# RWKV recurrence in a decoder layer: three dependent products a chunk replaced by one product with matrices folded for the whole unit

### What is the reference?

```python
def wkv_scan(r, w, k, v, a, b, s0):
    """S_t = S_{t-1} diag(w_t) + (S_{t-1} a_t) b_t^T + v_t k_t^T ; y_t = S_t r_t."""
    def step(s, inp):
        r_t, w_t, k_t, v_t, a_t, b_t = inp
        sa = jnp.einsum('nhvk,nhk->nhv', s, a_t)
        s = s * w_t[:, :, None, :] + sa[..., None] * b_t[:, :, None, :] + v_t[..., None] * k_t[:, :, None, :]
        return s, jnp.einsum('nhvk,nhk->nhv', s, r_t)
    s_T, ys = lax.scan(step, s0.astype(jnp.float32), xs)
```

### What was edited?

For every chunk the map of the state is now prepared ahead of the hops: S' = (I + M) S + N, scaled by the decay of the chunk. With A the removal rows, K and B the keys and rates, X the inverse, these are computed by the unit, for all its chunks in a row: `turned` (A transposed; values transposed), `akv` (masked A K times V), `zed` (the solve: X applied to the rows of B), `emm` (M, the transition, to which the identity is added in `MT`), `enn` (N, the additive part, scaled by the decay into SBUF as `NS`). For the output rows the same is done with the receptance (`RF`, `RT`). A hop is then one 128x128 product, `MT` times the state of both heads, and one VectorE instruction (product times decay plus `NS`) that writes the next state; the first hop of a pair, from a zero state, has no product. The gram products take each head's half of the rows by itself. The matrix `X` is spread to 64x64 by GpSimd instead of VectorE. The projections are as wide as the unit (384 or 260 columns in place of 448 or 324), and `SLOT` has six hops in place of 18. The inverse levels, `y` and `w`, move up in the list by one or two fills.

```diff
-EXTRA, LEAD = 64, 64
...
-HOPS = ("rhs", "u", "s")
 FILLS = 16
-SLOT = ["weights", "decay", ("fill", 0), "hop",
-        "grams", "squares", ("fill", 1), "hop",
-        "rate", ("fill", 2), "matrix", "hop",
-        ("y", 0), ("fill", 3), "x0", "hop",
-        "sums", "ksum", "hop",
-        ("y", 1), ("fill", 4), ("masks", 0), "hop",
-        "centre", ("fill", 5), ("masks", 1), "key_rate", "keys", "hop",
-        ("w", 1), "var", ("fill", 6), "norms", "hop",
-        ("y", 2), "turned_keys", ("fill", 7), "hop",
-        ("w", 2), ("fill", 8), "decays", "hop",
-        "turned_values", "keys_out", "evac_k", ("products", "k"), "hop",
-        ("y", 3), ("fill", 9), "key_rates", "cut_k", "hop",
-        ("w", 3), ("fill", 10), ("products", "b"), "bonus", "removal", "hop",
-        ("y", 4), ("fill", 11), "rows_out", "low_k", "hop",
-        ("w", 4), ("fill", 12), "values_out", "hop",
-        ("fill", 13), "gate", "spread", "hop",
-        "last_y", ("fill", 14), "receptance", "hop",
-        "last_t", ("fill", 15), "hop",
-        "evac_r", "evac_v", "output", "cut_v"]
+SLOT = ["weights", "decay", ("fill", 0), "grams", "squares",
+        ("fill", 1), "matrix", "zed",
+        ("fill", 2), "zed_out", ("y", 0), "rate",
+        ("fill", 3), "x0", "emm", "sums", ("y", 1),
+        ("fill", 4), "emm_out", "centre", "key_rate", "enn", ("w", 1), "enn_out",
+        ("fill", 5), ("y", 2), "hop",
+        ("fill", 6), "ksum", "keys", ("w", 2),
+        ("fill", 7), "var", "norms", ("y", 3), "hop",
+        ("fill", 8), "evac_k", "turned_keys", "decays", ("w", 3),
+        ("fill", 9), "keys_out", ("products", "k"), ("y", 4), "hop",
+        ("fill", 10), ("w", 4), "turned",
+        ("fill", 11), "key_rates", "cut_k", "removal", "turned_out", "bonus", "last_y", "hop",
+        ("fill", 12), ("products", "b"), "low_k", "spread", "akv",
+        ("fill", 13), "akv_out", "gate", "receptance", "last_t", "hop",
+        ("fill", 14), "hop",
+        ("fill", 15), "evac_r", "evac_v", "output", "cut_v"]
...
-        BK, AB, KB = sb("BK", UC, 2, C), sb("AB", UC, 2, C), [sb(f"KB{s}", UC, 2, C) for s in range(2)]
-        HA = [[sb(f"HA{b}{h}", UC, C) for h in range(2)] for b in range(QUNITS)]
-        HR = [sb(f"HR{h}", OT) for h in range(2)]
-        RB = sb("RB", OT)
-
-
-        LT, XT = matrix_at, [sb(f"XT{s}", UC, C) for s in range(2)]
+        BK, AF, RF = sb("BK", UC, 2, C), sb("AF", UC, C), sb("RF", OT)
+        GA, KB, AT, SV = matrix_at, [sb(f"KB{s}", UC, 2, C) for s in range(2)], [sb(f"AT{s}", UC, C) for s in range(2)], [sb(f"SV{s}", UC, 2, C) for s in range(2)]
+        HR, RB, RT_ = [sb(f"HR{h}", OT) for h in range(2)], sb("RB", OT), sb("RT", OT)
+
+
+        XI = [sb(f"XI{s}", UC, C) for s in range(2)]
         Gs, X, XQ, across = sb("Gs", UC, Q), sb("X", UC, Q), sb("XQ", UC, Q), sb("across", UC, Q)
-        SU = [sb(f"SU{s}", UC, 2, 2, C) for s in range(2)]
-        rhs, SP, ends = sb("rhs", C), sb("SP", C), sb("ends", 2, HD)
+        MT, NS, ST, s0, ends = sb("MT", UC, 2, C), sb("NS", UC, HD), sb("ST", UC, HD), [sb(f"s0{s}", HD) for s in range(2)], sb("ends", 2, HD)
...
-        GG = psum[:, 0:2, :].rearrange("p b n -> p (b n)")[:, 0:2 * UW].rearrange("p (c h t) -> p c h t", c=UC, h=2)
-        G = [GG[:, :, h, :] for h in range(2)]
-        GOWN = [bank(1)[:, TAILP:TAILP + OT], bank(3)[:, TAILP:TAILP + OT]]
-        TK = [bank(h)[:, 0:UW].rearrange("p (c t) -> p c t", c=UC) for h in range(2)]
+        G = [bank(h)[:, 0:UW].rearrange("p (c t) -> p c t", c=UC) for h in range(2)]
+        GB = psum[:, 0:2, 0:UW].rearrange("p b (c t) -> p b c t", c=UC)
+        GOWN = [bank(h)[:, TAILP:TAILP + OT] for h in range(2)]
+        TK, VT, AKV = G, G[0], G[1]
         YQ, WQ = (bank(2)[:, i * UC * Q:(i + 1) * UC * Q].rearrange("p (c t) -> p c t", c=UC) for i in range(2))
-        TV = bank(3)[:, 0:UW].rearrange("p (c t) -> p c t", c=UC)
-        RH, UU, SS, Y = bank(4)[:, 0:C], bank(4)[:, C:2 * C], bank(4)[:, 2 * C:3 * C], bank(4)[:, 3 * C:3 * C + OT]
+        FOLD, FOWN = bank(3)[:, 0:UW].rearrange("p (c t) -> p c t", c=UC), bank(3)[:, TAILP:TAILP + OT]
+        HOP = bank(4)[:, UW:UW + HD]
+        N = bank(4)[:, 0:UW].rearrange("p (c t) -> p c t", c=UC)
...
+                def spread(n):
+                    k = chunks_of(n)
+                    vec_i.wait(pool, (f"x{LEVELS - 1}", n))
+                    after(pool, pool_p, "b1", n + 1)
+                    if valid(n - 2):
+                        pe_f.wait(pool, ("z", n - 2))
+                    halves = lambda t: t.rearrange("p c (g t) -> p c g t", g=C // Q)
...
-                def turned_values(n):
-                    k = chunks_of(n)
+                def turned(n):
+                    pe_i.wait(act, ("at", n))
+                    if valid(n - 2):
+                        pe_f.wait(act, ("m", n - 2))
+                    act_i.done(("at", n), nc.scalar.activation(nc_of(AT[n % 2], n), nc_of(FOLD, n), ACT.Copy))
                     pe_i.wait(act, ("vt", n))
-                    if valid(n - 2):
-                        if tail(n - 2):
-                            pe_c.wait(act, ("y", n - 2))
-                        else:
-                            pe_c.wait(act, ("s", chunks_of(n - 2) - 1, n - 2))
+                    if valid_post(n - 2):
+                        pe_c.wait(act, ("y", n - 2))
...
+                def key_values(n):
+                    pe_i.wait(act, ("akv", n))
+                    for h in range(2):
+                        act_i.done((f"akv{h}", n), nc.scalar.activation(SV[n % 2][half[h], 0:chunks_of(n), h, :], AKV[half[h], 0:chunks_of(n), :], ACT.Copy))
+
...
                 def last_t(n):
                     pe_i.wait(act, ("last_t", n))
-                    act_i.done(("last_t", n), nc.scalar.activation(XT[n % 2][upper[1], 0:chunks_of(n), Q:C], TV[upper[1], 0:chunks_of(n), 0:Q], ACT.Copy))
-
...
-                        act_p.wait(act, ("pc", u))
+                    pool_i.wait(act, ("xi", n))
+                    act_i.done(("last_t", n), nc.scalar.activation(XI[n % 2][lower[1], 0:chunks_of(n), 0:Q], WQ[lower[1], 0:chunks_of(n), :], ACT.Copy))
+
+                def solved(u):
+                    pe_f.wait(act, ("z", u))
+                    for h in range(2):
+                        act_f.done((f"z{h}", u), nc.scalar.activation(KB[u % 2][half[h], 0:chunks_of(u), h, :], FOLD[half[h], 0:chunks_of(u), :], ACT.Copy))
+                    if tail(u):
                         for h in range(2):
-                            act_c.done((f"sp{h}", c, u), nc.scalar.activation(SP[half[h], :], SU[u % 2][half[h], c, 0, h, :], ACT.Copy, scale=PC[half[h], b, c:c + 1]))
+                            act_f.done((f"q{h}", u), nc.scalar.activation(HR[h][half[h], :], FOWN[half[h], :], ACT.Copy))
 
...
-                    after(vec, act_p, "rows", v - 1)
-                    for h in range(2):
-                        vec_p.done((f"a{h}", v), nc.vector.scalar_tensor_tensor(AB[half[h], 0:n, h, :], by_chunk(kn[b], v)[half[h]], -1.0, by_chunk(pp[b], v)[half[h]], ALU.mult, ALU.mult))
+                    after(vec, pe_i, "at", v - 1)
+                    vec_p.done(("a", v), nc.vector.scalar_tensor_tensor(nc_of(AF, v), by_chunk(kn[b], v), -1.0, by_chunk(pp[b], v), ALU.mult, ALU.mult))
 
...
                 def chunk_matrix(n):
                     k = chunks_of(n)
                     pe_i.wait(vec, ("g", n))
-                    for h in range(2):
-                        vec_i.done((f"l{h}", n), nc.vector.tensor_tensor(LT[half[h], 0:k, :], G[h][half[h], 0:k, :], over(before[half[h], :], n), ALU.mult))
-
-                def masks(n, h):
-                    k, b, o = chunks_of(n), part(n), half[1 - h]
-                    if valid(n - QUNITS):
-                        pe_c.wait(vec, ("rhs", k - 1, n - QUNITS))
-                    vec_i.done((f"m{h}", n), nc.vector.tensor_tensor(HA[b][h][o, 0:k, :], G[h][o, 0:k, :], over(before[o, :], n), ALU.mult))
+                    vec_i.done(("ga", n), nc.vector.tensor_tensor(GA[:, :, 0:k, :], GB[:, :, 0:k, :], before[:, None, None, :].to_broadcast([P, 2, k, C]), ALU.mult))
                     if tail(n):
-                        if valid(n - QUNITS):
-                            pe_c.wait(vec, ("y", n - QUNITS))
-                        vec_i.done((f"rb{h}", n), nc.vector.tensor_tensor(RB[half[h], :], GOWN[h][half[h], :], upto[half[h], :], ALU.mult))
-                        vec_i.done((f"hr{h}", n), nc.vector.tensor_tensor(HR[h][o, :], GOWN[h][o, :], upto[o, :], ALU.mult))
+                        after(vec, pe_f, "z", n - QUNITS)
+                        after(vec, pe_c, "y", n - QUNITS)
+                        for h in range(2):
+                            o = half[1 - h]
+                            vec_i.done((f"rb{h}", n), nc.vector.tensor_tensor(RB[half[h], :], GOWN[h][half[h], :], upto[half[h], :], ALU.mult))
```

(154 more changed lines are left out.)

154 lines of the change are left out of this document (51 added, 103 removed).

### Where does the old version spend its time?

The page is one execution under the profiler, slowest core; times in us unless marked ns, Lnnn a source line. Parts: engine busy times, 40 slices in busy tenths (PEclk is TensorE's granted clock), DMA queues, the critical chain, the costliest instruction groups (busy, mean ns, idle before and its releaser), DMA issues. The chain is left out here.

```text
span 1302.2 us, 41410 instructions; the slowest of 8 cores (1274.5 to 1302.2 us)
## 1 busy us (share of the span) xinstructions
PE 1183.9 (91%) x18370; PEld 944.8 (73%) x18370; DVE 628.0 (48%) x1784; ACT 558.0 (43%) x1160; POOL 207.8 (16%) x186
## 2 busy tenths in 40 slices
PE   5599979789999999999999999999999998799997
PEld 3499866677676676666667667667666786799997
DVE  0700116256675676666666656567666563211003
ACT  4321124355564555554555554555555433031103
POOL 0621200041221121121121122122122100000000
PEclk9699979897997998987888978899899799889999
DMA  6061220301001001001001000100000500999920
GB/s 215 1 199 37 84 71 33 121 2 51 4 4 52 4 3 53 4 3 53 4 3 53 4 3 5 51 4 5 19 4 25 241 4 4 311 339 343 375 99 18
DMA packets 15658, 94.56 MB, mean 73 GB/s; under 512 B 3164, under 2 KB 7016, under 8 KB 8568
## 3 DMA queue, kind: packets, MB, share of 16 engines
q1 hardware_dynamic: 15480, 91.91, 20.6%
HBM read 90.00 MB, written 1.90 MB: 71 GB/s over the span
## 5 line engine op out<-in xcount | busy, mean ns | idle before, releaser
L939 ACT ACTIVATE rwkv_SP<-rwkv_SU,rwkv_PC 64x64 f32<-64x64 f32 x272 | 94.0, 346 | 118.1 <-DVE rwkv_SU L1117 101.6
L1101 DVE COPY rwkv_SU<-psum 64x64 f32<-64x64 f32 x272 | 59.9, 220 | 102.3 <-PE psum L1343 96.7
L1117 DVE SCALAR_TENSOR_TENSOR rwkv_SU<-psum,rwkv_PC,rwkv_SP 64x64 f32<-64x64 f32 x240 | 67.9, 283 | 65.8 <-PE psum L1347 60.2
L107 PE MATMUL psum<-h_high,rwkv_w_high_k 128*128 128x448 f32 (+1 forms) x192 | 87.8, 457 | 5.6 <-DVE rwkv_w_low_k L973 5.5
L107 PE MATMUL psum<-h_high,rwkv_w_high_v 128*128 128x448 f32 (+1 forms) x192 | 89.7, 467 | 0.0
L755 POOL TENSOR_TENSOR rwkv_pp<-rwkv_cs,rwkv_sg 128x384 f32<-128x384 f32 x16 | 16.1, 1007 | 378.1 <-DVE rwkv_cs L1002 378.1
L108 PE MATMUL psum<-h_low,rwkv_w_high_v 128*128 128x448 f32 (+1 forms) x192 | 71.3, 371 | 0.0
L108 PE MATMUL psum<-h_low,rwkv_w_high_k 128*128 128x448 f32 (+1 forms) x192 | 71.0, 370 | 0.0
L109 PE MATMUL psum<-h_high,rwkv_w_low_v 128*128 128x448 f32 (+1 forms) x192 | 70.9, 369 | 0.0
L109 PE MATMUL psum<-h_high,rwkv_w_low_k 128*128 128x448 f32 (+1 forms) x192 | 70.8, 369 | 0.0
L1347 PEld LDWEIGHTS psum<-rwkv_SU,rwkv_KB 128*64 128x64 f32 x544 | 27.7, 139 | 57.9 <-DVE rwkv_SU L1101 31.0
(11 more groups left out here) (294 smaller groups left out, 2763.6 us busy)
## 6 DMA issues: line engine op xcount, KB each, us to landing
end_ring<-in_w_ff SPq DMA_DIRECT2D x14, 2048.0 KB, 33.6
panel_raw<-in_panels SPq DMA_DIRECT2D x10, 1024.0 KB, 6.7
x<-in_w_kv SPq DMA_DIRECT2D x8, 1024.0 KB, 4.8
gate_tiles<-in_w_gates SPq DMA_DIRECT2D x4, 2048.0 KB, 16.4
x<-in_xT SPq DMA_DIRECT2D x4, 1028.0 KB, 14.8
x<-in_w_r SPq DMA_DIRECT2D x8, 512.0 KB, 5.7
end_ring<-in_w_out SPq DMA_DIRECT2D x2, 2048.0 KB, 26.8
x<-in_w_ff SPq DMA_DIRECT2D x2, 2048.0 KB, 36.4
```

What stands on the lines that cost most here:

```text
L107: nc.tensor.matmul(out, w_hi, x_hi, start=k == 0, stop=False)
L939: act_c.done((f"sp{h}", c, u), nc.scalar.activation(SP[half[h], :], SU[u % 2][half[h], c, 0, h, :], ACT.Copy, scale=PC[half[h], b, c:c + 1]))
L1101: vec_c.done((f"u{h}", c, u), nc.vector.tensor_copy(SU[u % 2][half[h], c, 1, h, :], UU[half[h], :]))
L1117: vec_c.done((f"s{h}", c, u), nc.vector.scalar_tensor_tensor(dst, SS[half[h], :], PC[half[h], b, c:c + 1], SP[half[h], :], ALU.mult, ALU.add))
```

### What were the times without the change?

| | before |
|---|---|
| time, median of 3 runs | 1293.87 us (1293.14 to 1319.72) |
| profiled execution, span of its slowest core | 1302.2 us |
| spans of the 8 cores | 1274.5 to 1302.2 us |
| granted TensorE clock, median of the dies | 0.911 and 0.915 |
| TensorE matmul busy | 1183.9 us (91%) |
| VectorE busy | 628.0 us (48%) |
| ScalarE busy | 558.0 us (43%) |
| GpSimd busy | 207.8 us (16%) |

### What happened to the run time?

New time over old: 0.9248, so faster.

| | before | after |
|---|---|---|
| time, median of 4 runs each | 1297.32 us (1293.14 to 1319.72) | 1198.54 us (1197.02 to 1245.43) |
| ratio after to before | | 0.9248, 95% interval 0.9214 to 0.9281 |
| granted TensorE clock, median of the dies | 0.911, 0.915 | 0.964, 0.965 |
| TensorE matmul busy | 1183.9 us (91%) | 1091.1 us (91%) |
| VectorE busy | 628.0 us (48%) | 484.0 us (41%) |

A forecast was written before the change was run, and what follows sets the result against it. TensorE was taken to bound the recurrence. Net about 25 us in 200 us, so 100 us over the stage, less new waits: 1294 - 100 + 25 = 1219, with denser bulk products 1213 us; range 1170 to 1258.

The forecast's parts named there:

- TensorE is the bound: In the recurrence TensorE bounds the kernel, busy 93.91 of 100 us.
- The exchange of products: Recurrence, per 200 us: hop products save 30 us; bulk products add 20 to 25, new hop about 6, own columns 3.
- The gram products: Gram products on half the rows: about 4 us less per 200 us of the recurrence.
- The idle time: Before the hop, 12.3 us in 200 us goes; new waits cost 1 to 1.5 us a unit, some 30 us.
- The projections: Projections lose 64 of 448 (or 324) columns: 0.1 us less for each of 96 triples, 9 us in 200.
- The granted clock: Recurrence, slower case: fewer wide columns, more small products; clock falls from 0.86 towards 0.75, ending at 1310 us; chance slower 0.03.

### Why the prediction held, and where a step of it failed

The terms: a unit is six chunks (five in every third unit) of 64 positions for two heads; the kernel works through 24 units in slots, one unit a slot; a hop carries the state over one chunk, in the old kernel by three dependent products with VectorE and ScalarE work between them, in the new one by one product; a fold is a product that the new kernel takes ahead of the hops, for all chunks of a unit. "The old kernel with a short hop chain" is one in which VectorE has fewer instructions in a hop and ScalarE none, while TensorE's products are unchanged; it leaves out the recurrence of the state. "Projections wide" and "narrow" are 64 columns wider than the unit, and as wide as it. "Full clock" is 2.4 GHz, "half clock" 1.2 GHz.

**The outcome.** Forecast were 1213 us, range 1170 to 1258; measured were 1198.5 us, 0.9248 of before. A slot of the recurrence went from 34.09 to 29.65 us.

**TensorE is the bound: right.** With 64 more columns in each projection product, the changed kernel's recurrence took 18.2 us more; with VectorE's work put back above its old amount (133 us busy in 200 us) it took 5.5 us more, and the kernel 1201 us for 1199.

**The exchange of products (old hop products out; folds and new hops in) about cancels: right.** In slots with the hops of six chunks, wholly at full clock in both kernels, the old hop products held TensorE for 4.8 us; in the changed kernel the three folds hold it for 2.5 us, the turned removal rows and the keys by values 1.2 us and the new hops 1.4 us, 5.2 us in all. The gram products, expected to give some 0.7 us a unit, gave 0.2 us (2.1 to 1.9 us). The old kernel with a short hop chain, output products in turn and narrow projections was 4.7 us of 688 us away from the changed one, and at full clock, by the fit, its slot was 0.3 us shorter (29.16 against 29.50 us). The algebra of the change, taken as work for TensorE, is worth nothing.

**The idle time (2 us a unit before the hops go, 1 to 1.5 us of new waits come): right in size.** It went from 2.01 to 1.38 us a slot: the waits before the hops went. Of the 11 us of idle time in 200 us that the new kernel has, 6.9 us are waits of the inverse levels for VectorE, and 3.7 us have no releaser in the trace.

**The projections (1.5 us a unit for narrower ones): the term was mis-sized, and it isn't a term by itself.** That is 36 us over the recurrence. Narrow projections gave 14.5 us in the old kernel with a short hop chain and output products in turn, and are worth 18.2 us in the changed one, since part of a width fills idle time; in the old kernel as it stood they made it 1.1 to 1.8% slower, because the clock fell (6.5 to 10.2 us at half clock a slot).

**The granted clock: the step that failed.** The sum was taken at the old mix of clocks, and the clock came in only as a danger: fewer wide columns and more small products might bring it down. It rose, from 0.91 to 0.96, and the time that TensorE spent at 1.2 GHz in a slot fell from 6.49 to 0.43 us, which is 1.97 of the 4.44 us that a slot became shorter. Without it the change would have given little over half of what it did, some 2.5 us a slot.

**So the number was in part luck.** The forecast saving, 75 to 81 us over 24 units, is 3.1 to 3.4 us a slot. At full clock the slot gave 2.47 us, less than that, mostly because the projections and the gram products gave less; the clock gave 1.97 us that stood in no term. The two errors have opposite signs.

**The output products: not seen.** Issued head by head, 24 instructions held TensorE for 2.9 us, and in the old kernel with a short hop chain the clock fell in or right behind them, in every pair of the middle slots and on every core; issued in turn (both heads' first products, then both heads' second) they took 1.5 us. In that kernel this alone took the recurrence from 727.7 to 702.9 us.

**The main cause, as measured.** Steps from the old kernel towards the new, by 23 slots of the recurrence, with the length of a slot at full clock and its time at half clock:

| step | recurrence, us | slot at full clock, by the fit | time at half clock a slot |
|---|---|---|---|
| old kernel | 771.5 | 31.97 | 6.49 |
| short hop chain: fewer VectorE instructions, no ScalarE, TensorE's products unchanged | 727.7 | 30.55 | 3.18 |
| output products in turn | 702.9 | 30.11 | 1.02 |
| narrow projections | 688.4 | 29.16 | 2.13 |
| all the rest of the change (folds, one hop product in place of three, order of the list): the new kernel | 683.7 | 29.50 | 0.43 |

So half of the gain, 43.8 of 87.8 us, is the shorter dependent chain a chunk, by which idle time and half-clock time fell together, and 24.8 us are the order of the output products. With the short hop chain the kernel took 1249 us, 0.9625 of before. The folds are what makes the short chain possible in a kernel that still computes the recurrence (the steps with the short chain left it out). The last step's own 4.7 us come by the clock alone, as at full clock, by the fit, it costs 0.3 us a slot. By the ratios of the whole times the four steps are some 49, 20, 19 and 10 us. Since the steps were taken in one order, and narrow projections alone even cost time, the shares hold for that order.

**What brings the clock down.** In the old kernel it fell where TensorE was 94% busy by its records, and where those records are of small products with gaps of 0.3 to 1.5 us. At the end of a slot with the output products, old kernel, core 7:

```profile
590.82 0.33 PE L1343 MATMUL psum<-rwkv_rhs,rwkv_XT 64*64 64x64 f32 x4 [0.51 <-DVE rwkv_rhs L1097]
...
595.96 0.33 PE L1358 MATMUL psum<-rwkv_HR,rwkv_SU 128*64 128x64 f32 x2
596.22 0.33 PE L1359 MATMUL psum<-rwkv_RB,rwkv_SU 64*64 64x64 f32 x2
...
601.81 0.48 PE L1339 MATMUL psum<-rwkv_SU,rwkv_HA 128*64 128x64 f32 x4 [1.45 <-DVE rwkv_SU L1126]
602.22 0.58 PE L1254 MATMUL psum<-rwkv_AB,rwkv_BK 128*128 128x128 f32 x1
```

From 589 to 599 us there are no wide projection products, and a gap of 1.45 us begins at 600.4 us; the clock fell at 600.8 us. The slot with this stretch and the one behind it (us, busy us of each engine, clock last but two):

```profile
568.40:602.20 33.80, 30.26 (x683) 23.17 (x679) 23.50 (x69) 19.82 (x41) 7.27 (x7) 0.98 0.02 5
602.20:640.70 38.50, 37.14 (x664) 26.73 (x662) 22.10 (x66) 17.41 (x42) 5.72 (x7) 0.75 0.12 44
```

The second slot has a clock of 0.75 and takes 38.5 us. The runs show more than one thing that raised the clock: a shorter hop chain, a shorter output block and wider columns each did. None of them alone orders the kernels. The old kernel with the short hop chain had 1.05 us of idle time a slot and 3.18 us at half clock, the changed one 1.38 us and 0.43 us. Yet in the changed kernel each of the 18 falls in the middle slots came right after one of its longest gaps, of 0.95 to 1.90 us. What exactly brings the clock down stays open.

The Trainium skill, "TensorE: Matmul & The Clock Gate", section "What's actually happening", says that the two states are 1.2 and 2.4 GHz; in the 18 middle slots the clock records of the traces have these two alone (behind the recurrence, some traces also have records of 0.81 of full speed). Its section "HAM oscillation — how this bites in real kernels" puts the fall down to idle gaps of TensorE between bursts of matmuls. The changed kernel's falls agree with that. But in the middle slots of the old kernel the longest gap on any core was 1.46 us, TensorE was 94% busy by the records, and with the short hop chain the clock fell in or behind the output products before the gap of 1.3 us that follows them had ended, in each pair; so gaps alone don't tell it, and the measurement decides.

### What carries over to other kernels?

When TensorE looks 94% busy, read its granted clock beside it, slot by slot, and split a difference into full-clock length and half-clock time before you explain it: here these were 56% and 44% of what a slot gained. A chain of small dependent products was expensive here through its gaps and the clock that went with them, not through its products, so shorten what stands between the products (evacuations, helper instructions of other engines) even if the work stays the same. And measure before you trim filler columns from a kernel whose clock is not at full: the same trim made the old kernel 1.4% slower, and gave 14.5 us of recurrence in the old kernel with a short hop chain and output products in turn, and 18.2 us in the new.

### What did the runs show of the hardware?

- The output products of two heads, whose outputs lie in the two halves of PSUM's partitions: four 64-column fp32 instructions of the same kind, two of each head, held TensorE for 0.26 us, as long as two did when a head's first and second product followed one another; 24 of them took 1.5 us against 2.9 us. In the slow order a head's second product and the other head's first, whose outputs also lie in different halves, started 0.26 us apart too, so different halves are not enough; the runs show that the order decides, and not by what. The Trainium skill, "TensorE: Matmul & The Clock Gate", section "Part 3: Packing small matmuls — row/col tiling", says that products at different tile positions of the array run at the same time; the fast order agrees.
- A microsecond at half clock made a slot only 0.31 to 0.38 us longer in the six kernels with over 2 us a slot at half clock, not 0.5 us. A likely reason, not tested, is that part of a slot is waiting or fill that the clock doesn't stretch.
- Taking the waits off one group of TensorE's products moved the same 12 us of idle time in 200 us to the next group that needs VectorE, and made the recurrence 42 us longer (771.5 to 813.4 us), while its full-clock length by the fit stayed (31.97 and 32.04 us a slot).
- Behind the recurrence TensorE got through 778 instructions in 100 us at a granted clock of 0.86 and 856 at 0.97, while busy nearly all the time (100.00 and 99.41 us busy).
